# A hybrid encoder layer: another order of work inside the attention step, three transpose banks, one output bank

## The chip, the core and the metric

The kernel runs on one NeuronCore of a Trainium2 chip. The metric is the device time of one execution in microseconds (us). Names used below: PE is TensorE (matrix products and transposes, which write to PSUM banks), DVE is VectorE, ACT is ScalarE, POOL is GpSimd, and SP is SyncE, which in this kernel issues every DMA, in program order, on one queue. An engine works through its own instructions in order. Between engines, order is kept with semaphores: a `wait_ge` holds back everything behind it on that engine.

## What is computed

One layer of a hybrid encoder, for a prompt of 1024 rows and 8 short sequences of 16 rows each (128 "sample" rows). The part that the change touches is stick-breaking attention with 16 heads of 64 channels:

```python
def sb_block(qb, qpos, k, v):
    kpos = jnp.arange(k.shape[2])
    z = jnp.einsum('bhtd,bhsd->bhts', qb, k) * SB_SCALE
    mask = (kpos[None, :] < qpos[:, None])[None, None]
    log_keep = jnp.where(mask, jax.nn.log_sigmoid(-z), 0.0)
    after = lax.cumsum(log_keep, axis=3, reverse=True) - log_keep
    w = jnp.where(mask, jnp.exp(jax.nn.log_sigmoid(z) + after), 0.0)
    return jnp.einsum('bhts,bhsd->bhtd', w, v)
...
    proj = h @ w_in
...
    k_all = jnp.concatenate([past_k.astype(k.dtype), k], axis=2)
    v_all = jnp.concatenate([past_v.astype(v.dtype), v], axis=2)
    o = sb_attention(q.astype(f32), k_all.astype(f32), v_all.astype(f32), past_k.shape[2])
```

The prompt has no past; each sample sequence has 512 cached key and value rows per head.

## The kernel before

The program is a chain of stages. `stage_pairs`, the one that is changed, does the attention in 8 **turns**, one for each pair of heads. Six turns run in a loop of three passes with two turns each; the last two are written out.

A turn has 14 **double units** (`DU`), each the work of both heads on a block of 128 query rows and up to 512 keys, and two of them for the sample rows (`("s", 0)`, `("s", 1)`). The turn runs in **steps**; a double unit d passes through the engines as a pipeline:

- PE `scores` (L723 products, L729 mask; L736 to L740 for samples) into two banks `z`, in step d;
- ACT `sigmoids` (L898 `keep`, L902 `wgt`), DVE `scan` (L1003, the running product), POOL (L1048, the weights);
- PE `transposes` of the weights (L753) into a bank `tp`, and DVE copies out of it (L977, `w_t`);
- PE `values` (L767; L774 and L778 for samples) into a bank `o`, and ACT `read_o` (L912, L916).

Around this, PE has other work in each step. **fill** (L674) is the input projection of the next turn, 12 blocks of 24 products (three for each of 8 pieces, since the operands are split in a high and a low part); its 96 pieces of three are spread evenly over two slots for each step. **rows** (L693) turns a finished block of new keys or values (k0, k1, k2, v0, v1, v2), in the slot behind the one where its block ended; DVE copies it to `kv_out` (L959, L956) and SP stores it: three DMAs for a block, ten (two and eight small ones) for k2 and v2, which hold the sample rows. **cache** (L709) turns the cached keys of one sample sequence, eight in a turn, numbered 0 to 7; the samples' scores need four of them each. The keys come by `cache_k` (L596), 16 DMAs of 64 KB into the one buffer `kc`: cache 0 waits for all 16 of the first group and cache 4 for all 16 of the second, and a group may be loaded when the one before has been turned (cache 3, cache 7). `turn_o` (L786) turns the samples' output.

SP follows the same steps: in a step first the stores of rows, then those of gates and the loads of the projection's weights (`weight`, L129, 512 KB, after blocks 2, 5, 8 and 11, when DVE has split the weights that lay in the buffer), then `cache_k` or `cache_v` in the steps named in the code.

Transposes, rows, cache and `turn_o` share two `tp` banks in turn: each waits until DVE has drained the event two before it. The two `o` banks alternate in the same way.

Of the kernel before, what the change touches and what calls it, by code (L numbers as in the profile page):

```python
# [42 lines left out]
PT = SEQ // P  # L43
# [15 lines left out]
HEAD = 4  # L59
# [316 lines left out]
def double_units():  # L376


    out = []
    for t in range(PT):  # L380
        n = (t + 1) * P
        top = max(0, n - n % 512 if n % 512 else n - 512)
        out.append(("p", t, top, n - top, True, top == 0))
        if top:
            out.append(("p", t, 0, top, False, True))
        if t == 4:
            out.append(("s", 0))
    return out + [("s", 1)]


DU = double_units()
# [10 lines left out]

UNITS = [u for d in range(ND) for u in units_of(d)]
NU = len(UNITS)
STEPS = ND + 2
SLOTS = 2 * STEPS
S_AT = [d for d in range(ND) if DU[d][0] == "s"]
U_OLD = [2 * d + 1 for d in S_AT]
CACHE_AT = {1: 0, 2: 1, 3: 2, 4: 3, 8: 4, 9: 5, 10: 6, 11: 7}
TURN_AT = {S_AT[0] + 3: 0, S_AT[1] + 2: 1}  # L410

O_BANKS = [("p", t) for t in range(5)] + [("s", 0)] + [("p", t) for t in range(5, PT)] + [("s", 1)]
NO = len(O_BANKS)


# [56 lines left out]
def tp_events(last):  # L472
    ev = []
    for s in range(STEPS):
        ev += ROWS_AT[last][2 * s]
        if 0 <= s - 1 < ND:
            ev += [("w", 2 * s - 2), ("w", 2 * s - 1)]
        ev += ROWS_AT[last][2 * s + 1]
        if s in CACHE_AT:
            ev.append(("cache", CACHE_AT[s]))  # L480
        if s in TURN_AT:
            ev.append(("o", TURN_AT[s]))
    return ev


# [7 lines left out]
class Turn:  # L493
# [5 lines left out]
    def tp(self, ev):  # L499
        return HEAD + len(KV) + NTP * self.i + TP[self.last].index(ev) + 1  # L500

    def unit(self, u):
        return HEAD + NU * self.i + u + 1


def stage_pairs(nc, S, A, b0, u0, tiles, next_tiles):


    N = NH // 2
    assert NTP % 2 == 0 and NO % 2 == 0 and NU % 4 == 0 and N % 2 == 0, (NTP, NO, NU)  # L510
    with ExitStack() as ctx:
        def sb(name, shape, dt=F32):
            return ctx.enter_context(nc.sbuf_tensor(name, shape, dt))
# [27 lines left out]

        acc = [bank("acc0"), bank("acc1")]
        zb = [bank("z0"), bank("z1")]
        tp = [bank("tp0"), bank("tp1")]
        ob = [bank("o0"), bank("o1")]

        kc_in, vc_in, o_stored = sem("kc_in"), sem("vc_in"), sem("o_st")
        kv_stored = [sem(f"kv_st{n}") for n in range(2)]
# [35 lines left out]
        with nc.Block() as block:  # L584
            @block.sync
            def _(sp):
# [56 lines left out]
                for t in turns(sp.Fori):  # L643
                    for s in range(STEPS):
                        if s == 0:
                            cache_v(t, 0)
                        for ev in ROWS_AT[t.last][2 * s] + ROWS_AT[t.last][2 * s + 1]:
                            store_rows(t.i + 1, KV.index(ev), t.tp(ev))
                        for m in BLOCKS_AT[t.last][s]:
                            if m // 3 == (0 if t.last else 2):  # L650
                                store_gate(t, m % 3)
                            if m % 3 == 2:
                                weight(t, m // 3)
                        if s == 5:
                            cache_k(t.i, 1, t.tp(("cache", 3)))
                        if s == 9:
                            cache_v(t, 1)
                        if s == 12 and not t.last:
                            cache_k(t.i + 1, 0, t.tp(("cache", 7)))
                    sp.wait_ge(S.tp_drained, t.tp(("o", 1)))  # L660
                    sp.dma_start(S.d_o[ds(t.i, 1)].rearrange("a p n -> (a p) n"), o_t[:, :]).then_inc(o_stored, 16)
                for s, n in ((kv_stored[0], KV0), (kv_stored[1], KV1), (o_stored, 16), *((g, 16) for g in gate_stored)):
                    sp.wait_ge(s, DMA_HEAD + N * n)
# [2 lines left out]
            def _(pe):  # L666
# [19 lines left out]
                def turn_rows(ev, n, staged, free):  # L686
                    pe.wait_ge(S.acc_read_a, staged)
                    pe.wait_ge(S.tp_drained, free)
                    m = KV.index(ev)
                    src = stage[m % 2] if n is None else stage[STAGE_OF[m]]  # L690
                    out = tp[(m if n is None else n) % 2]
                    for r in range(3):
                        last = pe.transpose(out[:, r * P:(r + 1) * P], src[:, r * P:(r + 1) * P], S.ident[:, :])  # L693
                    last.then_inc(S.tp_done, 1)

                def rows_of(t, slot):
                    for ev in ROWS_AT[t.last][slot]:
                        turn_rows(ev, TP[t.last].index(ev), b_end(t.i, KV.index(ev)), t.tp(ev) - 2)

                def open_tp(t, ev):  # L700

                    pe.wait_ge(S.tp_drained, t.tp(ev) - 2)
                    return tp[TP[t.last].index(ev) % 2]

                def cache_t(t, b):
                    pe.wait_ge(kc_in, 512 * t.i + 256 * (b // 4 + 1))
# [49 lines left out]
                def values(t, d):  # L756
                    u = 2 * d
                    pe.wait_ge(S.tp_drained, t.tp(("w", u + 1)))
                    o = ob[o_bank(d) % 2]
                    w0, w1 = w_t[u % 4], w_t[u % 4 + 1]  # L760
                    if DU[d][0] == "p":
                        _, r, s0, n, first, final = DU[d]
                        if first:
                            pe.wait_ge(S.o_read, HEAD + NO * t.i + o_bank(d) - 1)
                        for c in range(n // P):
                            for h, w in enumerate((w0, w1)):
                                last = pe.matmul(o[64 * h:64 * h + 64, 0:P],  # L767
                                                 v_rows[t.par][:, s0 // P + c, 64 * h:64 * h + 64], w[:, c, :],
                                                 start=(first and c == 0), stop=(final and c == n // P - 1))
                                if c == n // P - 1:  # L770
                                    last.then_inc(S.av_done, 1)
                        return
                    pe.wait_ge(S.o_read, HEAD + NO * t.i + o_bank(d) - 1)
                    pe.matmul(o[:, 0:P], w0[:, 0, :], v_rows[t.par][:, PT, :], start=True, stop=False).then_inc(S.av_done, 1)  # L774
                    pe.wait_ge(vc_in, 128 * t.i + 64 * (DU[d][1] + 1))
                    for c in range(4):
                        for b in range(4):
                            last = pe.matmul(o[32 * b:32 * b + 32, 0:P], w1[:, c, 32 * b:32 * b + 32],  # L778
                                             vc[:, b, :, c, :], start=False, stop=(c == 3))
                    last.then_inc(S.av_done, 1)  # L780
# [17 lines left out]
                for t in turns(pe.Fori):  # L798
                    for s in range(STEPS):
                        if s < ND:  # L800
                            scores(t, s)
                        fill(t, 2 * s)
                        rows_of(t, 2 * s)
                        if 0 <= s - 2 < ND:
                            values(t, s - 2)
                        if 0 <= s - 1 < ND:
                            transposes(t, s - 1)
                        fill(t, 2 * s + 1)
                        rows_of(t, 2 * s + 1)
                        if s in CACHE_AT:  # L810
                            cache_t(t, CACHE_AT[s])
                        if s in TURN_AT:
                            turn_o(t, TURN_AT[s])

            @block.scalar
            def _(act):
# [88 lines left out]
                def read_o(t, d):  # L905
# [1 line left out]
                    if o_bank(d) == 0:  # L907
                        act.wait_ge(o_stored, DMA_HEAD + 16 * t.i)
                    kind, r = DU[d][:2]
                    src = ob[o_bank(d) % 2]  # L910
                    if kind == "p":
                        act.activation(o_t[:, r * P:(r + 1) * P], src[:, 0:P], ACT.Copy).then_inc(S.o_read, 1)  # L912
                    else:
# [8 lines left out]
                for t in turns(act.Fori):  # L922
                    for s in range(STEPS):
                        if s < ND:
                            sigmoids(t, 2 * s)
                            sigmoids(t, 2 * s + 1)
                        if 0 <= s - 2 < ND and (DU[s - 2][0] == "s" or DU[s - 2][5]):
                            read_o(t, s - 2)
                        for m in BLOCKS_AT[t.last][s]:
                            if t.last:  # L930
                                last_block(t, m)
# [6 lines left out]
            def _(dve):  # L938
# [21 lines left out]

                def drain(t, ev):

                    src = tp[TP[t.last].index(ev) % 2]
                    kind, x = ev
                    if kind in "kv":
                        drain_rows(t.i + 1, 1 - t.par, ev, src, t.tp(ev))
# [49 lines left out]
                for t in turns(dve.Fori):  # L1016
                    for s in range(STEPS):
                        if s < ND:
                            scan(t, 2 * s)
                        for ev in ROWS_AT[t.last][2 * s]:  # L1020
                            drain(t, ev)
                        if s < ND:
                            scan(t, 2 * s + 1)
                        if 0 <= s - 1 < ND:
                            drain(t, ("w", 2 * s - 2))
                            drain(t, ("w", 2 * s - 1))
                        for ev in ROWS_AT[t.last][2 * s + 1]:
                            drain(t, ev)
                        if s in CACHE_AT:
                            drain(t, ("cache", CACHE_AT[s]))  # L1030
                        if s in TURN_AT:
                            drain(t, ("o", TURN_AT[s]))
                        for m in BLOCKS_AT[t.last][s]:
                            if not t.last and m // 3 in (0, 3):
                                low(stage[STAGE_OF[m]], "kvgq"[m // 3], m % 3, 1 - t.par, b_end(t.i, m))
# [1662 lines left out]
```

## Time and profile before

| | |
|---|---|
| median of 3 runs | 2816.05 us (2813.18 to 2821.95) |
| the profiled execution: its time | 2819.61 us |
| its span, first to last instruction | 2817.9 us |
| mean granted TensorE clock | 0.968 of full |
| busy share of the span: PE, DVE, ACT, POOL | 95%, 54%, 30%, 13% |

The span is what the rows of the trace add up to; the profiled execution lies 3.6 us above the median. Of the span, `stage_pairs` takes from about 38 to 852 us, and the turns begin at 79.6 us. In rows of a timeline each line is a run of like instructions: start, duration, engine, line of the code, operation, tiles, shape, count, and in brackets how long the engine was idle before and what released it. Starts of two rows of one engine give the time that the first took with its share of hand-over.

### The profile page before, as it was taken

The page shows a single profiled execution, that of the slowest core. Times are in us where ns is not written, and L with a number is a line of the kernel's source. Part 1 is how long each engine was busy: PE and PEld are TensorE (multiplying, and loading weights), DVE is VectorE, ACT ScalarE, POOL GpSimd, SP SyncE. Part 2 cuts the span into 40 slices and gives each one's busy share as a digit, 9 for nine tenths or more (in the row PEclk, how much of TensorE's full clock was granted, in tenths as well). Part 3 has the DMA queues.
Part 4 walks back from the last instruction along what each step waited for, and adds up shares of the span by engine and source line. Part 5 has one row for each costly group of instructions (what it writes and reads, how often), then busy time and mean ns, then how long its engine had stood idle before and what let it go on. Part 6 is the DMA issues. An engine that isn't in the chain of part 4 may idle for free. (4 is left out here: it accounts for less than half of the span.)

```text
span 2817.9 us, 48052 instructions
## 1 busy us (share of the span) xinstructions
PE 2665.3 (95%) x17088; PEld 2511.3 (89%) x17088; DVE 1518.5 (54%) x2581; ACT 853.0 (30%) x1566; POOL 365.1 (13%) x327
## 2 busy tenths in 40 slices
PE   6999999999987999999979999999999999999798
PEld 6888888887867989999979999899999999999697
DVE  4565655665563766675653343444444444444745
ACT  4443434333332433433341112211111111111533
POOL 0232322322230111111100002100000000000300
PEclk8999999999997999999989999999999999999799
DMA  5444344465432242435345333311111111111012
GB/s 139 95 83 83 98 92 93 88 85 82 90 74 46 32 95 32 96 33 76 51 166 196 138 104 121 131 45 40 43 45 37 45 43 39 45 37 45 29 37 93
DMA packets 331854, 214.31 MB, mean 76 GB/s; under 512 B 117828, under 2 KB 312216, under 8 KB 331672
## 3 DMA queue, kind: packets, MB, share of 16 engines
q1 hardware_dynamic: 331672, 211.98, 32.4%
q8 instruction: 102, 1.67, 0.3%
q14 instruction: 80, 0.66, 0.1%
HBM read 164.51 MB, written 47.41 MB: 75 GB/s over the span
## 5 line engine op out<-in xcount | busy, mean ns | idle before, releaser
L136 ACT ACTIVATE w_hi<-w_raw 128x1024 fp32r<-128x1024 f32 x171 | 180.6, 1057 | 806.8 <-PE f_acc L159 449.4
L159 PE MATMUL f_acc<-operand_hi,w_hi 128*128 128x384 f32 x1056 | 354.1, 335 | 0.0
L159 PE MATMUL f_acc<-operand_lo,w_hi 128*128 128x384 f32 x1056 | 353.5, 335 | 0.0
L159 PE MATMUL f_acc<-operand_hi,w_lo 128*128 128x384 f32 x1056 | 353.5, 335 | 0.0
L1048 POOL TENSOR_TENSOR wgt<-wgt,left 128x128 f32<-128x128 f32 (+2 forms) x224 | 227.5, 1027 | 596.0 <-DVE left L1003 367.0
L674 PE MATMUL acc<-operand_hi,w_hi 128*128 128x384 f32 x792 | 289.3, 365 | 5.5 <-PEq L209 5.5
L143 DVE TENSOR_TENSOR w_lo<-w_raw,w_hi 128x1024 fp32r<-128x1024 f32 x171 | 211.6, 1238 | 151.1 <-ACT w_hi L136 150.0
L159 PE MATMUL sacc<-operand_hi,w_hi 128*128 128x384 f32 x768 | 268.5, 350 | 4.6 <-DVE w_lo L143 3.1
L674 PE MATMUL acc<-operand_hi,w_lo 128*128 128x384 f32 x792 | 268.3, 339 | 0.0
L674 PE MATMUL acc<-operand_lo,w_hi 128*128 128x384 f32 x792 | 267.8, 338 | 0.0
L1003 DVE TENSOR_TENSOR_SCAN left<-keep,left 128x128 f32<-128x128 f32 (+2 forms) x224 | 220.9, 1011 | 74.9 <-ACT keep L898 70.8
L159 PE MATMUL sacc<-operand_lo,w_hi 128*128 128x384 f32 x768 | 260.4, 339 | 0.0
L159 PE MATMUL sacc<-operand_hi,w_lo 128*128 128x384 f32 x768 | 260.0, 339 | 0.0
L159 PEld LDWEIGHTS f_acc<-operand_hi,w_hi 128*128 128x128 f32 x1056 | 199.0, 188 | 0.3 <-issue 0.3
L159 PEld LDWEIGHTS f_acc<-operand_lo,w_hi 128*128 128x128 f32 x1056 | 198.8, 188 | 0.3 <-issue 0.3
L159 PEld LDWEIGHTS f_acc<-operand_hi,w_lo 128*128 128x128 f32 x1056 | 198.8, 188 | 0.0
L2323 DVE TENSOR_TENSOR x_t<-x_t,f_acc 128x384 f32<-128x384 f32 x264 | 142.8, 552 | 94.9 <-PE f_acc L2192 94.9
L2192 PE MATMUL f_acc<-f_act_hi,w_hi 128*128 128x384 f32 x528 | 180.4, 342 | 4.8 <-issue 3.9
L2192 PE MATMUL f_acc<-f_act_lo,w_hi 128*128 128x384 f32 x528 | 179.8, 341 | 0.0
L2192 PE MATMUL f_acc<-f_act_hi,w_lo 128*128 128x384 f32 x528 | 179.8, 340 | 0.0
L674 PEld LDWEIGHTS acc<-operand_hi,w_hi 128*128 128x128 f32 x792 | 150.8, 190 | 32.4 <-issue 26.7
L898 ACT ACTIVATE keep<-z 128x128 f32<-128x128 f32 (+2 forms) x224 | 109.3, 488 | 216.6 <-PE z L729 108.9
(335 smaller groups left out, 5311.2 us busy)
## 6 DMA issues: line engine op xcount, KB each, us to landing
w_raw<-in_w_in SPq DMA_DIRECT2D x65, 512.0 KB, 9.0
k_cache<-in_cache_k SPq DMA_DIRECT2D x256, 64.0 KB, 2.1
v_cache<-in_cache_v SPq DMA_DIRECT2D x64, 256.0 KB, 5.2
w_raw<-in_w_gate SPq DMA_DIRECT2D x22, 512.0 KB, 3.8
w_raw<-in_w_up SPq DMA_DIRECT2D x22, 512.0 KB, 3.9
w_raw<-in_w_down SPq DMA_DIRECT2D x22, 512.0 KB, 3.7
s_gate_a<-gate SPq DMA_DIRECT2D x24, 192.0 KB, 2.0
s_o<-o_t SPq DMA_DIRECT2D x8, 576.0 KB, 10.4
```

The source lines that it names most:

```text
L136: act.activation(S.w_hi[u0 % 2][:, :], S.raw[u0 % 2][:, :], ACT.Copy).then_inc(S.hi_done, 1)
L143: dve.tensor_tensor(S.w_lo[u0 % 2][:, :], S.raw[u0 % 2][:, :], S.w_hi[u0 % 2][:, :].bitcast(F32), ALU.subtract).then_inc(S.lo_done, 1)
L159: last = pe.matmul(acc[:, 0:RBN], w[:, k, :], a[:, k, rows], start=(n == 0), stop=(n == 3 * kts - 1 and more is None))
L674: last = pe.matmul(a[:, 0:RBN], w[:, k, :], x[:, k, rows], start=(k == 0 and n == 0), stop=(k == KT - 1 and n == 2))
L898: act.activation(keep[u % 2][:, 0:n], zb[u % 2][:, 0:n], ACT.Sigmoid, scale=-SB_SCALE)\
L1003: dve.tensor_tensor_scan(rev(lf, c0, c1), rev(k, 0, n), rev(k, 0, n), lf[:, c1:c1 + 1], ALU.mult, ALU.bypass).then_inc(S.p_done, 1)
L1048: pool.tensor_tensor(w[:, 0:n], w[:, 0:n], left[left_of(u)][:, c0 + 1:c1 + 1], ALU.mult)\
L2192: last = pe.matmul(a[:, 0:RBN], w[:, k, (d % 4) * P:(d % 4 + 1) * P], r[:, k, rb_cols(rb)], start=(m == 0), stop=(m == 5))
L2323: ins = dve.tensor_tensor(x[:, d, rb_cols(rb)], x[:, d, rb_cols(rb)], acc[slot("down", n)][:, 0:RBN], ALU.add)
```

## The change

The same products are computed. Inside the step their order is another, and a turn has 17 steps for 16: `values` now come three steps behind the scores, directly behind the `scores` of the step; cache and `turn_o` follow; then both slots of fill with their rows, as one stretch; the transposes of the step before stand last. The second sample unit comes two places earlier. Cache 0 to 3 stand in steps 0 to 3 (before: 1 to 4), cache 4 to 7 in steps 7 to 10 (before: 8 to 11). There are three `tp` banks, so that an event waits for the one three before it, and a single `o` bank, so that the values of a new block of rows wait until ACT has read the last. SP issues the second `cache_k` in step 4 (before: 5), ahead of the stores of v0.

```diff
-        if t == 4:
-            out.append(("s", 0))
-    return out + [("s", 1)]
+        if t in (4, 6):
+            out.append(("s", (t - 4) // 2))
+    return out
...
-STEPS = ND + 2
+LAG = 3
+STEPS = ND + LAG
...
-CACHE_AT = {1: 0, 2: 1, 3: 2, 4: 3, 8: 4, 9: 5, 10: 6, 11: 7}
-TURN_AT = {S_AT[0] + 3: 0, S_AT[1] + 2: 1}
+CACHE_AT = {0: 0, 1: 1, 2: 2, 3: 3, 7: 4, 8: 5, 9: 6, 10: 7}
+TURN_AT = {d + LAG + 1: j for j, d in enumerate(S_AT)}
...
+    def bank_free(self, ev):
+
+        return self.tp(ev) - (3 if TP[self.last].index(ev) >= 2 else 2)
...
-        tp = [bank("tp0"), bank("tp1")]
-        ob = [bank("o0"), bank("o1")]
+        tp = [bank("tp0"), bank("tp1"), bank("tp2")]
+        ob = bank("o")
...
-                        if s == 5:
+                        if s == 4:
                             cache_k(t.i, 1, t.tp(("cache", 3)))
...
                     sp.wait_ge(S.tp_drained, t.tp(("o", 1)))
+                    sp.wait_ge(S.o_read, HEAD + NO * (t.i + 1))
...
-                            pe.wait_ge(S.o_read, HEAD + NO * t.i + o_bank(d) - 1)
+                            pe.wait_ge(S.o_read, HEAD + NO * t.i + o_bank(d))
...
                     for s in range(STEPS):
                         if s < ND:
                             scores(t, s)
-                        fill(t, 2 * s)
-                        rows_of(t, 2 * s)
-                        if 0 <= s - 2 < ND:
-                            values(t, s - 2)
-                        if 0 <= s - 1 < ND:
-                            transposes(t, s - 1)
-                        fill(t, 2 * s + 1)
-                        rows_of(t, 2 * s + 1)
+                        if 0 <= s - LAG < ND:
+                            values(t, s - LAG)
                         if s in CACHE_AT:
                             cache_t(t, CACHE_AT[s])
                         if s in TURN_AT:
                             turn_o(t, TURN_AT[s])
+                        fill(t, 2 * s)
+                        rows_of(t, 2 * s)
+                        fill(t, 2 * s + 1)
+                        rows_of(t, 2 * s + 1)
+                        if 0 <= s - 1 < ND:
+                            transposes(t, s - 1)
...
                         if s < ND:
                             scan(t, 2 * s)
-                        for ev in ROWS_AT[t.last][2 * s]:
-                            drain(t, ev)
-                        if s < ND:
-                            scan(t, 2 * s + 1)
-                        if 0 <= s - 1 < ND:
-                            drain(t, ("w", 2 * s - 2))
-                            drain(t, ("w", 2 * s - 1))
-                        for ev in ROWS_AT[t.last][2 * s + 1]:
-                            drain(t, ev)
                         if s in CACHE_AT:
                             drain(t, ("cache", CACHE_AT[s]))
                         if s in TURN_AT:
                             drain(t, ("o", TURN_AT[s]))
+                        if s < ND:
+                            scan(t, 2 * s + 1)
+                        for ev in ROWS_AT[t.last][2 * s] + ROWS_AT[t.last][2 * s + 1]:
+                            drain(t, ev)
+                        if 0 <= s - 1 < ND:
+                            drain(t, ("w", 2 * s - 2))
+                            drain(t, ("w", 2 * s - 1))
```

On SP, in the middle of a turn (the turn that is written out; L614 and L618 store rows, L129 loads weights, L596 loads cached keys), the order before:

```order
L129 DMA w_raw<-in_w_in 128x8x128 [waits w_lo_done]
L614 DMA out_new_k_prompt<-kv_out 128x2x64 [waits tp_drained]
L614 DMA out_new_k_prompt<-kv_out 128x2x64
L618 DMA out_new_k_sample<-kv_out 16x2x64 x8
L614 DMA out_new_v_prompt<-kv_out 128x2x64 [waits tp_drained]
L614 DMA out_new_v_prompt<-kv_out 128x2x64 x2
L596 DMA k_cache<-in_cache_k 128x2x64 [waits tp_done]
L596 DMA k_cache<-in_cache_k 128x2x64 x15
```

and the same place of the changed program, whose lines are numbered five higher (L619, L623, L601):

```order
L619 DMA out_new_k_prompt<-kv_out 128x2x64 [waits tp_drained]
L619 DMA out_new_k_prompt<-kv_out 128x2x64
L623 DMA out_new_k_sample<-kv_out 16x2x64 x8
L129 DMA w_raw<-in_w_in 128x8x128 [waits w_lo_done]
L601 DMA k_cache<-in_cache_k 128x2x64 [waits tp_done]
L601 DMA k_cache<-in_cache_k 128x2x64 x15
L619 DMA out_new_v_prompt<-kv_out 128x2x64 [waits tp_drained]
L619 DMA out_new_v_prompt<-kv_out 128x2x64 x2
```

The weight load moved from ahead of the ten stores of k2 to directly ahead of the cached keys, and the stores of v0 moved behind them. (Block 2 of the fill ends in step 3 before and in step 4 now, since the same 96 pieces lie over 17 steps; k2 is turned in the second half of step 4 now, in the first half before.)

On PE, before, around cache 4, which ends step 8 (L693 rows v2, L774 and L778 values of the first sample unit, L753 transposes, L674 nine products of fill):

```order
L693 MATMUL tp<-ident,qkv_stage 128x128 x3
L774 MATMUL o<-v_rows,w_t 128x128
L778 MATMUL o<-v_cache,w_t 32x128 x16
L753 MATMUL tp<-ident,wgt 128x128 x4
L674 MATMUL acc<-operand_hi,w_hi 128x384
...
L709 MATMUL tp<-ident,k_cache 128x128 x4
```

and in the changed program, where cache 4 (L715) stands near the start of step 7 (L759 transposes of step 6, L729 and L735 scores, L773 values, L680 fill):

```order
L759 MATMUL tp<-ident,wgt 128x128 x8
L729 MATMUL z<-k_hi,q_hi 128x256 x2
L729 MATMUL z<-k_hi,q_lo 128x256 x2
L729 MATMUL z<-k_lo,q_hi 128x256 x2
L735 MATMUL z<-mask_prompt,ident_bf 128x128 x2
L773 MATMUL o<-w_t,v_rows 64x128 x2
L715 MATMUL tp<-ident,k_cache 128x128 x4
L680 MATMUL acc<-operand_hi,w_hi 128x384
```

Scores and values now stand side by side, the fill stands in one piece, and cache 4 has moved ahead by all of step 8 and most of step 7.

## Rows read from the trace of the kernel before

**Rows 1.** One turn by engine: busy us (count), PE clock, DMA share, GB/s

```profile
79.60:176.01 96.41, 94.69 (x745) 80.63 (x744) 59.06 (x85) 38.98 (x92) 28.20 (x28) 1.00 0.46 91
```

**Rows 2.** PE's waits, 70 to 840 us: total us, times, longest

```profile
PE tp L753 <- DVE kv_out L956: 6.9, 7, 1.0
PE tp L693 <- ACT qkv_stage L829: 5.3, 2, 5.0
PE tp L709 <- DVE w_t L977: 3.6, 7, 1.1
```

**Rows 3.** Timeline of PE, end of the second turn and steps 4 to 8 of the third

```profile
265.27 0.42 PE L674 MATMUL acc<-operand_hi,w_hi 128*128 128x384 f32 x1
...
268.47 0.38 PE L774 MATMUL o<-v_rows,w_t 128*128 128x128 f32 x2
...
299.14 0.49 PE L693 MATMUL tp<-ident,qkv_stage 128*128 128x128 f32 x3
...
300.36 1.14 PE L753 MATMUL tp<-ident,wgt 128*128 128x128 f32 x8
301.26 0.42 PE L674 MATMUL acc<-operand_hi,w_hi 128*128 128x384 f32 x1
...
302.93 0.60 PE L709 MATMUL tp<-ident,k_cache 128*128 128x128 f32 x4
303.46 0.50 PE L723 MATMUL z<-k_hi,q_hi 64*128 64x512 f32 x2
...
304.35 0.44 PE L674 MATMUL acc<-operand_hi,w_hi 128*128 128x384 f32 x1
...
306.13 1.09 PE L767 MATMUL o<-w_t,v_rows 128*64 128x128 f32 x16
...
309.33 0.39 PE L736 MATMUL z<-k_new,q_diag 128*128 128x128 f32 x2
...
310.70 0.44 PE L674 MATMUL acc<-operand_hi,w_hi 128*128 128x384 f32 x1
...
329.15 0.60 PE L709 MATMUL tp<-ident,k_cache 128*128 128x128 f32 x4
```

**Rows 4.** Timeline of SP in the same turn, from the stores of k2

```profile
300.96 1.96 SPq L614 DMA_DIRECT2D out_new_k_prompt<-kv_out  x2
303.10 3.85 SPq L618 DMA_DIRECT2D out_new_k_sample<-kv_out  x8
...
312.18 9.43 SPq L596 DMA_DIRECT2D k_cache<-in_cache_k  x16
```

**Rows 5.** DMA issues by line: count, KB each, median us to landing

```profile
k_cache<-in_cache_k SPq DMA_DIRECT2D x256, 64.0 KB, 2.1
```

**Rows 6.** Timeline of SP, first key group for the next turn: first, second, last of seven

```profile
156.87 16.70 SPq L596 DMA_DIRECT2D k_cache<-in_cache_k  x16
...
251.88 0.41 SPq L129 DMA_DIRECT2D w_raw<-in_w_in  x1
252.53 11.12 SPq L596 DMA_DIRECT2D k_cache<-in_cache_k  x16
...
746.64 12.87 SPq L596 DMA_DIRECT2D k_cache<-in_cache_k  x16
```

**Rows 7.** Windows behind two idle stretches of PE, columns as in rows 1

```profile
274.50:277.00 2.50, 2.50 (x13) 2.38 (x14) 0.93 (x1) 1.31 (x2) 0.00 (x0) 0.50 0.17 22
685.40:688.50 3.10, 3.09 (x18) 2.43 (x18) 3.10 (x4) 2.19 (x5) 1.09 (x1) 0.50 0.10 27
688.50:690.00 1.50, 1.50 (x7) 1.50 (x6) 1.50 (x3) 0.00 (x0) 0.38 (x1) 0.50 0.57 131
```

**Rows 8.** Timeline of ACT: the sigmoids of one step, and a late read

```profile
304.45 0.60 ACT L898 ACTIVATE keep<-z 128x512 f32<-128x512 f32 x1 [3.67 <-PE z L723]
...
305.90 0.61 ACT L902 ACTIVATE wgt<-z 128x512 f32<-128x512 f32 x1
...
684.31 0.28 ACT L912 ACTIVATE o_t<-o 128x128 f32<-128x128 f32 x1 [9.73 <-DMA s_o<-o_t]
```

More of the change, by code:

```diff
@@ L408 @@
 U_OLD = [2 * d + 1 for d in S_AT]
-CACHE_AT = {1: 0, 2: 1, 3: 2, 4: 3, 8: 4, 9: 5, 10: 6, 11: 7}
-TURN_AT = {S_AT[0] + 3: 0, S_AT[1] + 2: 1}
-O_BANKS = [("p", t) for t in range(5)] + [("s", 0)] + [("p", t) for t in range(5, PT)] + [("s", 1)]
+CACHE_AT = {0: 0, 1: 1, 2: 2, 3: 3, 7: 4, 8: 5, 9: 6, 10: 7}
+TURN_AT = {d + LAG + 1: j for j, d in enumerate(S_AT)}
+O_BANKS = [("p", t) for t in range(5)] + [("s", 0), ("p", 5), ("p", 6), ("s", 1), ("p", 7)]
 NO = len(O_BANKS)
@@ L474, in tp_events @@
     for s in range(STEPS):
-        ev += ROWS_AT[last][2 * s]
-        if 0 <= s - 1 < ND:
-            ev += [("w", 2 * s - 2), ("w", 2 * s - 1)]
-        ev += ROWS_AT[last][2 * s + 1]
         if s in CACHE_AT:
@@ L482, in tp_events @@
             ev.append(("o", TURN_AT[s]))
+        ev += ROWS_AT[last][2 * s]
+        ev += ROWS_AT[last][2 * s + 1]
+        if 0 <= s - 1 < ND:
+            ev += [("w", 2 * s - 2), ("w", 2 * s - 1)]
     return ev
@@ L509, in stage_pairs @@
     N = NH // 2
-    assert NTP % 2 == 0 and NO % 2 == 0 and NU % 4 == 0 and N % 2 == 0, (NTP, NO, NU)
+    assert NTP % 3 == 2 and NO % 2 == 0 and NU % 4 == 0 and N % 2 == 0, (NTP, NO, NU)
     with ExitStack() as ctx:
@@ L690, in turn_rows @@
                     src = stage[m % 2] if n is None else stage[STAGE_OF[m]]
-                    out = tp[(m if n is None else n) % 2]
+                    out = tp[m % 2 if n is None else n % 3]
                     for r in range(3):
@@ L697, in rows_of @@
                     for ev in ROWS_AT[t.last][slot]:
-                        turn_rows(ev, TP[t.last].index(ev), b_end(t.i, KV.index(ev)), t.tp(ev) - 2)
+                        turn_rows(ev, TP[t.last].index(ev), b_end(t.i, KV.index(ev)), t.bank_free(ev))
                 def open_tp(t, ev):
-                    pe.wait_ge(S.tp_drained, t.tp(ev) - 2)
-                    return tp[TP[t.last].index(ev) % 2]
+                    pe.wait_ge(S.tp_drained, t.bank_free(ev))
+                    return tp[TP[t.last].index(ev) % 3]
                 def cache_t(t, b):
@@ L758, in values @@
                     pe.wait_ge(S.tp_drained, t.tp(("w", u + 1)))
-                    o = ob[o_bank(d) % 2]
+                    o = ob
                     w0, w1 = w_t[u % 4], w_t[u % 4 + 1]
@@ L772, in values @@
                         return
-                    pe.wait_ge(S.o_read, HEAD + NO * t.i + o_bank(d) - 1)
+                    pe.wait_ge(S.o_read, HEAD + NO * t.i + o_bank(d))
                     pe.matmul(o[:, 0:P], w0[:, 0, :], v_rows[t.par][:, PT, :], start=True, stop=False).then_inc(S.av_done, 1)
@@ L909, in read_o @@
                     kind, r = DU[d][:2]
-                    src = ob[o_bank(d) % 2]
+                    src = ob
                     if kind == "p":
@@ L926, in _ @@
                             sigmoids(t, 2 * s + 1)
-                        if 0 <= s - 2 < ND and (DU[s - 2][0] == "s" or DU[s - 2][5]):
-                            read_o(t, s - 2)
+                        if 0 <= s - LAG < ND and (DU[s - LAG][0] == "s" or DU[s - LAG][5]):
+                            read_o(t, s - LAG)
                         for m in BLOCKS_AT[t.last][s]:
@@ L961, in drain @@
                 def drain(t, ev):
-                    src = tp[TP[t.last].index(ev) % 2]
+                    src = tp[TP[t.last].index(ev) % 3]
                     kind, x = ev
@@ L1019, in _ @@
                             scan(t, 2 * s)
-                        for ev in ROWS_AT[t.last][2 * s]:
-                            drain(t, ev)
-                        if s < ND:
-                            scan(t, 2 * s + 1)
-                        if 0 <= s - 1 < ND:
-                            drain(t, ("w", 2 * s - 2))
-                            drain(t, ("w", 2 * s - 1))
-                        for ev in ROWS_AT[t.last][2 * s + 1]:
-                            drain(t, ev)
                         if s in CACHE_AT:
@@ L1032, in _ @@
                             drain(t, ("o", TURN_AT[s]))
+                        if s < ND:
+                            scan(t, 2 * s + 1)
+                        for ev in ROWS_AT[t.last][2 * s] + ROWS_AT[t.last][2 * s + 1]:
+                            drain(t, ev)
+                        if 0 <= s - 1 < ND:
+                            drain(t, ("w", 2 * s - 2))
+                            drain(t, ("w", 2 * s - 1))
                         for m in BLOCKS_AT[t.last][s]:
```

## The prediction

> **What bounds the kernel now.** I read the busy time by turn first, then PE's list of waits, then the timelines of PE and of SP through one turn. In the first turn PE is busy 94.69 of 96.41 us, DVE 59.06, ACT 38.98, POOL 28.20 [rows 1]: in this stage TensorE has next to no room, and the others follow it. The reader is to see in the list of waits how little there is to win by taking waits away: the transposes that wait for DVE to empty the bank with v2 (6.9 us in 7 turns), a wait for ACT in two turns (5.3) and cache turns that wait for a drained bank (3.6) [rows 2]. What remains is PE's own work, and the cost of cutting it in pieces. The time can thus fall by little. Whether it rises depends on what no engine waits for today: the DMA queue. In the timeline of SP the second group of cached keys is issued from 312.18 to 321.61 [rows 4], and PE turns cache 4 only at 329.15 [rows 3]: the queue runs some 6 us ahead of its user, landing included.
>
> **What the change takes away.** With three `tp` banks an event waits for the drain three before it. Behind rows v2 come two transposes, whose banks were drained in the step before, so the 6.9 us go; the 3.6 us before cache turns go in the same way. The 5.3 us come from ACT: once it waited 9.73 us for the stored output of the turn before [rows 8] and PE then ran at half clock for 4.6 us [rows 7]. Values come a step later now, so ACT reaches that read about 5 us later and waits half as long; but with one `o` bank the next values wait for that read. Of 5.3 and the 2.3 that the clock cost I count 5 as won. Sum: 15.5 us.
>
> **What the order costs or saves PE.** Fill in one piece of 18 products takes 3.20 us (265.27 to 268.47); in two pieces it takes 1.78 (304.35 to 306.13, values behind it) and 1.67 (301.26 to 302.93, a transpose behind it) [rows 3]. One piece saves 0.25 us. Two new neighbourhoods take some of it back: values directly behind scores, for which the trace has no row, and scores behind transposes, for which 302.93 to 303.46 (0.53 for four transposes, where eight take 0.90 [rows 3]) suggests 0.1. I take 0.13 a step: near the middle of 0 (all given back) and 0.25. Twelve steps in each of 8 turns have this form: 12.5 us won, between 0 and 24. The 17th step holds no new work; its values and fill were in the other steps.
>
> **What moves: the load of the second key group.** This carries the forecast. SP issues `cache_k` behind the ten stores of k2 and the weight load; before, the weight load lay ahead of k2 and the stores of v0 behind. Count from R, the moment when PE starts the rows of k2 in step 4.
>
> On SP: the first store of k2 is issued 1.8 us after R (299.14 [rows 3], 300.96 [rows 4]). Ten stores take 5.0 us: eight at 3.85, and two at the 0.59 that each of the 16 loads takes (9.43 / 16) [rows 4]. The weight load adds 0.65 (251.88 to 252.53) [rows 6]; it also waits for DVE's split of the last weights, which is done by about R + 4, so that is covered by the stores. The 16 loads: alone they take 9.43 us to issue [rows 4], directly behind a weight load between 11.12 and 16.70 in seven cases, the last of them 12.87 [rows 6]. The new place is directly behind a weight load; I take 12.9. The last lands 2.1 us from its issue [rows 5], about 1.6 after the run ends. Sum: R + 22.0.
>
> On PE: rows 0.5 and eight transposes 0.9; step 5: scores 0.9, values (12) 0.8, 15 products of fill at 3.20 / 18 = 2.7, rows v0 0.5, two transposes 0.2; step 6: sample scores 1.4 (309.33 to 310.70), values (16) 1.1, fill 3.2, transposes 0.9; step 7: scores (256 wide) 0.6, values (4) 0.3 [rows 3]. PE stands at cache 4 at R + 14.0; before, it was R + 30.0 (299.14 to 329.15).
>
> So PE waits 8.0 us in each of the 7 turns that turn rows; the last turn has none and loads early enough. Behind this wait stand PE's fill, rows v1 and transposes of step 7, then on DVE the drain of cache 4 and the second scan, and with them ACT and POOL: nothing covers it. Bounds: 4.5 if the loads take 9.43, 12.8 if they take 16.70 and the stores 6.0 as from 300.96 to 306.95 [rows 4].
>
> The Trainium skill (DMA: Bandwidth & Descriptors, section Queues, rings and completion order) says that each DMA engine consumes descriptors in ring order, and that what SP issues goes through one row of rings. By that rule the 1 MB of keys stands behind the 512 KB of weights: the sum by it is 2863, and without it 2829 (the second case below). The seven long loads against the short one agree with it.
>
> After such a wait PE restarts at half clock: 0.50 for at least 2.5 us behind the turn of the loop, for 3.1 + 1.5 us behind the 5 us wait for ACT [rows 7]. Half of 4.6 us is lost: 2.3 a turn (1.3 at the low end). Together 7 x (8.0 + 2.3) = 72 us.
>
> **The first key group** of the next turn was issued 19.1 us before that turn starts (156.87 [rows 6], 176.01 [rows 1]). In the new order block 8 ends later in the turn, and the weight split behind it stands behind two drains more; I estimate 16 us before. Cache 0 stands right behind the first scores now, 0.6 us into the turn. The load needs 12.9 + 1.6 = 14.5 us and has 16.6; with the 16.70 load it is 1.7 late. I add 3 us in all (0 to 10).
>
> **Edits that cost nothing.** One `o` bank: values of a new block of rows wait for ACT's read of the last. ACT ends its four sigmoids 3.1 us after the scores start (303.46 [rows 3], 305.90 + 0.61 [rows 8]) and reads for 0.28; a step is about 5.5 us, so the read is done 2 us before the next step's values. If it were not, each of the ten blocks in a turn would cost what it lacks. Scans behind the cache drain on DVE: POOL has until the end of the next step. SP's new wait before the store of the output: that read is done before the weight split that SP waits for anyway.
>
> **Sum.** 72 + 3 - 15.5 - 12.5 = +47 us: 2819.6 becomes 2867 for an execution like the profiled one, which lay 3.6 us over the median, and the median 2816 becomes 2863.
>
> **The rivals.**
> 1. *The weights do not lengthen the load.* Wait 4.5 and 1.3 for the clock: 7 x 5.8 = 41, less 28: +13, 2829. For it: the store run ahead is shorter than the gates' in the seven cases. Against: in all seven the load directly behind weights was longer.
> 2. *The load is in time, and the kernel is faster.* Then only the gains stand: 2788. It decides when wait and clock together fall below 28 / 7 = 4.0 us a turn, that is when the keys land less than about 2.7 us after PE needs them. For it: SP's slack of 6 us before. Against: PE's need comes 16 us earlier (30.0 to 14.0), the first load only some 5.6 (R + 13.0 to R + 7.4).
> 3. *Worse*: loads near 16.70, cache 0 late as well: 7 x (12.8 + 2.6) + 10 - 28 = +90, 2906.
> 4. *It cancels*: waits near 3 us against 28 us won, within 8 us of before.
>
> **Chances.** Forecast (2845 to 2885) 0.55; first rival 0.17; faster 0.11; worse 0.11; cancels 0.06. 0.3% is 8.4 us, about what a measurement of this kernel can tell from no change. Faster 0.11, same 0.06, slower 0.83. The range must leave out no more than 2 in 10: from just under the first rival, 2822, to 2900, most of the way to the worse case.
>
> **What would show it.** PE's list of waits in the changed profile: a wait of cache turns (L715) for the DMA of `k_cache` of some 8 us, seven times, one to a turn, at half clock behind it; the v2 wait gone; fill in pieces of 18 products at 3.2 us; `k_cache` issued directly behind `w_raw` in 11 to 17 us; turns of about 104 us for 96. Wrong would be: cache 4 released by PE's own order, the wait for L715 under 3 us, or a new wait of values for `o_t`, which the ACT rows exclude.

## The result, and the profile after

The changed kernel takes 2856.5 us, median of 4 runs (2852.9 to 2860.8), beside 2819.0 for the kernel before on the same chip: a ratio of 1.0128 [1.0111, 1.0144], some 36 us slower (in square brackets behind a ratio stands its 95% interval). The profiled execution took 2855.96 us where that of before took 2819.61: +36 for the +47 that were forecast.

PE's waits in the eight turns, 70 to 890 us, in full (total us, times, longest us; for before see [rows 2]):

```profile
PE tp L715 <- DMA k_cache<-in_cache_k: 62.0, 7, 12.9
PE z L729 <- issue: 2.1, 2, 1.2
PE z L729 <- ACT wgt L908: 0.8, 2, 0.4
PE o L773 <- DVE w_t L983: 0.2, 1, 0.2
```

All three waits of [rows 2] are gone. One line of size stands in their place: seven waits of a cache turn for its keys, 8.9 us each on the mean. The timeline of PE in the first of these turns, from the rows of k2 to the fill behind cache 4:

```profile
105.61 0.49 PE L699 MATMUL tp<-ident,qkv_stage 128*128 128x128 f32 x3
...
119.06 0.29 PE L735 MATMUL z<-mask_prompt,ident_bf 128*128 128x128 bf16 x2
119.28 0.44 PE L773 MATMUL o<-w_t,v_rows 128*64 128x128 f32 x4
125.54 1.12 PE L715 MATMUL tp<-ident,k_cache 128*128 128x128 f32 x4 [5.83 <-DMA k_cache<-in_cache_k]
126.31 0.67 PE L680 MATMUL acc<-operand_hi,w_hi 128*128 128x384 f32 x1
126.78 0.52 PE L680 MATMUL acc<-operand_lo,w_hi 128*128 128x384 f32 x1
```

The four transposes of cache 4 take 1.12 us where they took 0.60 [rows 3], and the second fill product starts 0.47 behind the first. Windows of PE show why: the whole first turn, the wait, the stretch behind it, and the seventh turn, where the wait is 12.6 us (columns as in [rows 1]):

```profile
80.91:182.03 101.12, 94.98 (x745) 83.26 (x744) 60.87 (x87) 38.73 (x92) 26.30 (x28) 0.97 0.43 87
119.28:125.50 6.22, 0.44 (x6) 0.20 (x4) 0.94 (x2) 1.21 (x4) 0.64 (x1) 0.80 0.52 119
125.50:128.90 3.40, 3.36 (x12) 3.36 (x13) 1.35 (x2) 0.00 (x0) 0.64 (x1) 0.50 0.17 39
703.30:810.62 107.32, 94.53 (x745) 82.95 (x745) 61.07 (x87) 37.49 (x91) 26.26 (x28) 0.94 0.53 82
```

While PE waits, DVE, ACT and POOL have next to nothing to do either: nothing covers the wait. Behind it the granted clock is 0.50, the level of 1.2 GHz, for some 3.4 us. The timeline of SP before the wait says what was late:

```profile
106.95 0.93 SPq L619 DMA_DIRECT2D out_new_k_prompt<-kv_out  x2
108.06 3.84 SPq L623 DMA_DIRECT2D out_new_k_sample<-kv_out  x8
112.21 0.41 SPq L129 DMA_DIRECT2D w_raw<-in_w_in  x1
112.87 10.78 SPq L601 DMA_DIRECT2D k_cache<-in_cache_k  x16
```

Ten stores and the weight load stand ahead of the keys. The last load goes out at 123.65; PE reads the keys 1.9 us later, and came to them at 119.65 (119.28 and the 0.37 that four such products take where the next row follows at once, as in the first experiment below).

### The profile page after: what moved, and what is told of

It is laid out like the page before. It is cut to its first block and busy times, and to the rows that moved or that the text cites. A ratio compares the mean times of both kernels' runs of the same rounds, so it can differ in the third digit from the quotient of the medians.

```text
span 2854.2 us, 48024 instructions
## 1 busy us (share of the span) xinstructions
PE 2660.2 (93%) x17088; PEld 2528.6 (89%) x17088; DVE 1529.5 (54%) x2581; ACT 852.1 (30%) x1566; POOL 348.2 (12%) x327
## 5 line engine op out<-in xcount | busy, mean ns | idle before, releaser
L680 PE MATMUL acc<-operand_hi,w_hi 128*128 128x384 f32 x792 | 286.4, 362 | 5.5 <-PEq L209 5.5
L1052 POOL TENSOR_TENSOR wgt<-wgt,left 128x128 f32<-128x128 f32 (+2 forms) x224 | 210.7, 946 | 650.5 <-DVE left L1009 468.5
L680 PE MATMUL acc<-operand_hi,w_lo 128*128 128x384 f32 x792 | 271.2, 342 | 0.0
L680 PE MATMUL acc<-operand_lo,w_hi 128*128 128x384 f32 x792 | 271.1, 342 | 0.0
L1009 DVE TENSOR_TENSOR_SCAN left<-keep,left 128x128 f32<-128x128 f32 (+2 forms) x224 | 241.5, 1091 | 40.9 <-ACT keep L904 38.5
L680 PEld LDWEIGHTS acc<-operand_hi,w_hi 128*128 128x128 f32 x792 | 153.7, 194 | 16.9 <-issue 11.2
```

Of the source, the lines that this page charges most:

```text
L680: last = pe.matmul(a[:, 0:RBN], w[:, k, :], x[:, k, rows], start=(k == 0 and n == 0), stop=(k == KT - 1 and n == 2))
L1009: dve.tensor_tensor_scan(rev(lf, c0, c1), rev(k, 0, n), rev(k, 0, n), lf[:, c1:c1 + 1], ALU.mult, ALU.bypass).then_inc(S.p_done, 1)
L1052: pool.tensor_tensor(w[:, 0:n], w[:, 0:n], left[left_of(u)][:, c0 + 1:c1 + 1], ALU.mult)\
```

## The experiments

Of each run the median is given, with the kernel before measured on the same chip (2820.97 us for the first four runs, 2819.41 for the last two).

**The keys ahead of the stores.** If the waits are all of the loss, the load need only be issued earlier: on SP alone, `cache_k` goes ahead of the stores of k2 and of the weight load, in the same step 4.

```diff
+                        if s == 4:
+                            cache_k(t.i, 1, t.tp(("cache", 3)))
                         for ev in ROWS_AT[t.last][2 * s] + ROWS_AT[t.last][2 * s + 1]:
                             store_rows(t.i + 1, KV.index(ev), t.tp(ev))
...
-                        if s == 4:
-                            cache_k(t.i, 1, t.tp(("cache", 3)))
```

> The changed kernel, with the second group of cached keys issued at the head of step 4, ahead of the stores of k2 and of the weight load. Theory A (the loss is the late load alone): the wait of cache 4 for the keys goes (62.0 us in 7 turns) and with it the half-clock stretches behind it (about 13 us); the time is about 2782 us, ratio to before near 0.987. Rival B (the new order on PE, the later values or the single output bank cost something themselves, and the DMA wait only stands in front of it): other waits come up on PE, and the time stays above 2810, ratio 0.997 or more.

Measured: 2782.3 us (2778.9 to 2789.4), ratio 0.9875 [0.9855, 0.9894]: faster than before, and some 74 us faster than the change as it was made. The timeline of SP in the third turn:

```profile
288.79 8.76 SPq L601 DMA_DIRECT2D k_cache<-in_cache_k  x16
297.80 0.97 SPq L619 DMA_DIRECT2D out_new_k_prompt<-kv_out  x2
298.96 4.59 SPq L623 DMA_DIRECT2D out_new_k_sample<-kv_out  x8
303.87 0.41 SPq L129 DMA_DIRECT2D w_raw<-in_w_in  x1
```

and that of PE at cache 4 of that turn:

```profile
305.11 0.44 PE L773 MATMUL o<-w_t,v_rows 128*64 128x128 f32 x4
305.48 0.66 PE L715 MATMUL tp<-ident,k_cache 128*128 128x128 f32 x4
305.90 0.42 PE L680 MATMUL acc<-operand_hi,w_hi 128*128 128x384 f32 x1
```

The last keys are issued at 297.55, 7.9 us before PE wants them, and PE goes from values to transposes to fill with no wait. Its list of waits holds nothing of `k_cache`, and one line that is new:

```profile
PE tp L715 <- DVE kv_out L962: 3.4, 2, 1.8
```

In the sixth and the seventh turn a cache turn waits 1.6 and 1.8 us for DVE, which just before had waited 3.5 and 3.7 us for stores of v; these stand behind the keys and the weights in the queue. Otherwise PE is full; the first turn is

```profile
79.92:173.20 93.28, 92.96 (x745) 81.38 (x744) 60.86 (x87) 38.73 (x92) 26.31 (x28) 1.00 0.47 94
```

So the late second key group is the whole loss, and without it the change gains. The spans differ by 2854.2 - 2777.4 = 76.8 us: 62.0 of waits, and 14.8 of all else. Most of that is PE's busy time: with the same products it is 14.5 us longer in the seven turns of the changed kernel than here (94.98 for 92.96 in the first), 2.1 a turn, as the half clock makes it: 0.50 for 3 us or more behind each of the seven waits.

**Stores first, weights behind.** The prediction charged the delay to two things: that the weights lengthen the load, or (its first rival) that it is only late by its place in the queue. Here the keys stand behind the ten stores but ahead of the weight load.

```diff
                         for ev in ROWS_AT[t.last][2 * s] + ROWS_AT[t.last][2 * s + 1]:
                             store_rows(t.i + 1, KV.index(ev), t.tp(ev))
+                        if s == 4:
+                            cache_k(t.i, 1, t.tp(("cache", 3)))
                         for m in BLOCKS_AT[t.last][s]:
```

> The changed kernel, with the weight load moved from ahead of the second key group to behind it; the stores of k2 stay ahead. Theory A (the 512 KB ahead in the queue lengthen the load): the 16 loads take about 9.4 us to issue instead of 10.8 to 18.2, the wait of cache 4 falls from 8.9 to about 4.5 us a turn, and the time is about 2825 us, ratio near 1.002. Rival C (the weights add only their own issue, 0.65 us): the loads still take 13 us or so, the wait is about 8.2, the time about 2851, ratio 1.011.

Measured: 2820.8 us (10 runs), ratio 1.0003 [0.9991, 1.0016]. PE's waits and SP's third turn:

```profile
PE tp L715 <- DMA k_cache<-in_cache_k: 24.5, 7, 4.3
```

```profile
306.95 3.85 SPq L623 DMA_DIRECT2D out_new_k_sample<-kv_out  x8
311.05 10.26 SPq L601 DMA_DIRECT2D k_cache<-in_cache_k  x16
321.63 0.37 SPq L129 DMA_DIRECT2D w_raw<-in_w_in  x1
```

In the seven turns the 16 loads take 8.31 to 10.26 us to issue, 9.5 on the mean; in the changed kernel, behind the weights, 10.78 to 18.20, 14.0 on the mean. With the 0.66 from the weight load to the keys (112.21 to 112.87) that is 5.2 a turn, 36 in seven, and the waits fell by 62.0 - 24.5 = 37.5. So of the 62 us of waits about three fifths come from the weight load standing ahead, two fifths from the place behind the stores. The first rival, in which weights don't lengthen a load, is refuted.

**The banks without the order.** The kernel before with three `tp` banks and one `o` bank, and nothing else.

```diff
-        tp = [bank("tp0"), bank("tp1")]
-        ob = [bank("o0"), bank("o1")]
+        tp = [bank("tp0"), bank("tp1"), bank("tp2")]
+        ob = bank("o")
...
-                    pe.wait_ge(S.tp_drained, t.tp(ev) - 2)
-                    return tp[TP[t.last].index(ev) % 2]
+                    pe.wait_ge(S.tp_drained, t.bank_free(ev))
+                    return tp[TP[t.last].index(ev) % 3]
```

> The kernel before, in its own order, with three transpose banks and one output bank alone. Theory A: the waits of transposes behind rows v2 (6.9 us) and of cache turns (3.6 us) go, the single output bank costs nothing: about 10 us less, ratio near 0.9965. Rival D: values of a new block wait for ACT's read of the last, as they stand before the sigmoids of the step are through: a new wait of values for o_t of 0.5 us or more for each of ten blocks in a turn, 40 us or more, ratio 1.01 or above.

Measured: 2805.0 us, ratio 0.9943 [0.9927, 0.996]; the turns end 15.4 us earlier (the next stage's first work on PE at 838.0 instead of 853.4). All of PE's waits in the turns, and its first and seventh turn:

```profile
PE tp L697 <- ACT qkv_stage L833: 5.0, 1, 5.0
PE z L727 <- DVE q_lo L948: 4.9, 2, 2.5
PE z L727 <- ACT wgt L906: 1.5, 2, 0.7
```

```profile
80.56:175.59 95.03, 94.31 (x747) 80.62 (x746) 58.88 (x85) 38.99 (x92) 28.21 (x28) 1.00 0.46 92
653.73:756.10 102.37, 97.33 (x745) 83.05 (x744) 59.45 (x87) 37.26 (x91) 28.21 (x28) 0.97 0.54 86
```

The waits for drained banks (6.9 and 3.6 in [rows 2]) are gone, no wait of values for `o_t` has come, and the late read of ACT still costs the seventh turn some 8 us: 5.0 of wait, and 97.33 of busy time for 94.31.

**Two banks in the new order.** The first experiment's kernel with two `tp` banks for three.

```diff
-        return self.tp(ev) - (3 if TP[self.last].index(ev) >= 2 else 2)
+        return self.tp(ev) - 2
...
-        tp = [bank("tp0"), bank("tp1"), bank("tp2")]
+        tp = [bank("tp0"), bank("tp1")]
```

> The same as the run with the keys first, but with two transpose banks instead of three (one is left unused). Theory A (the third bank carries part of the gain): rows k0, k2, v0 and v2 now stand directly ahead of two transposes, the second of which waits for the drain of the rows, about 1 us each, four times in 7 turns: 20 to 30 us more than the run with the keys first. Rival E (DVE drains in time, the banks do not matter): within 5 us of it.

Measured: 2809.2 us (7 runs), ratio 0.9964 [0.9952, 0.9975], 27 more than with three. PE's longest waits:

```profile
PE tp L759 <- DVE kv_out L962: 15.9, 14, 2.3
PE tp L759 <- DVE kv_out L965: 6.7, 14, 0.7
```

Rows and transposes now follow each other directly, so the third bank is worth 27 us in this order, for 15 in the old one (there together with the single `o` bank).

**The fill cut again.** The first experiment's kernel with half of a step's fill between scores and values, so that no piece has 18 products.

```diff
                             scores(t, s)
+                        fill(t, 2 * s)
                         if 0 <= s - LAG < ND:
                             values(t, s - LAG)
...
-                        fill(t, 2 * s)
```

> The run with the keys first, but with the first half of the fill put back between the scores and the values, so that the step has two pieces of fill again. Theory A (one piece of fill saves about 0.13 us a step net, as summed in the prediction): 10 to 25 us more than the run with the keys first (2782.29), about 2797, ratio near 0.992. Rival F (scores next to values cost as much as the cut saves): within 5 us of 2782. No step's work differs, and no wait on PE should come up.

Measured: 2795.2 us, ratio 0.9922 [0.9901, 0.9943], 13 more than uncut. PE's list shows no new wait in the turns; with the same products PE is busy longer, 94.75 us in the first turn for 92.96:

```profile
80.10:175.09 94.99, 94.75 (x745) 80.99 (x745) 59.76 (x87) 39.20 (x92) 26.26 (x28) 1.00 0.46 92
```

The timeline of a step shows only the pieces:

```profile
106.42 0.50 PE L729 MATMUL z<-k_hi,q_hi 64*128 64x512 f32 x2
...
107.31 0.44 PE L680 MATMUL acc<-operand_hi,w_hi 128*128 128x384 f32 x1
...
109.09 0.88 PE L773 MATMUL o<-w_t,v_rows 128*64 128x128 f32 x12
109.90 0.44 PE L680 MATMUL acc<-operand_hi,w_hi 128*128 128x384 f32 x1
```

Nine products take 1.78 us, as in [rows 3].

**Values two steps behind.** The first experiment's kernel with the old distance of values, and thus with 16 steps in a turn.

```diff
-LAG = 3
+LAG = 2
```

> The run with the keys first, with the values two steps behind the scores instead of three (and 16 steps in place of 17, as this follows from it). Theory A (the third step is what lets DVE drain the weights while PE does something else): values stand about 1 us behind the transposes that feed them, while two drains of 0.64 us and their hand-over lie between, so that PE waits 0.3 to 0.7 us in most of 14 steps: 25 to 60 us more than the run with the keys first, ratio 0.996 to 1.01. Rival G (the drains are hidden behind the scores): within 8 us of 2782.

Measured: 2826.3 us (10 runs), ratio 1.0021 [1.0009, 1.0032], 44 more. Part of it is seen in PE's waits:

```profile
PE o L773 <- DVE w_t L983: 21.3, 38, 1.1
PE tp L715 <- DMA k_cache<-in_cache_k: 6.4, 2, 3.3
PE o L773 <- ACT o_t L918: 6.1, 3, 4.7
```

Values directly behind scores need weights that DVE has just copied: 38 short waits. With the third step of distance they are gone, so it is a condition of the new order, not an addition to it. The 44 holds more than these 33.8 us: in the first three turns PE's busy time, too, is 0.9 to 1.0 us longer than in the first experiment. What makes up the rest stays open.

## Why the prediction was right, point by point

**The place and the cause** were right: PE waits for the second key group, once in each of seven turns, with half clock behind, and nothing else of size. Cache 4 was to come 14.0 us behind the rows of k2; they start at 105.61 in the first turn, so 119.65 is 14.04. The seven turns are 101.0 to 108.7 us long, 104.2 on the mean, for the 104 that were named as a sign.

**The size of the wait.** 8.0 a turn was forecast, 8.9 measured (5.8 to 12.9). In the first turn the first store came 1.3 us behind the rows of k2, not 1.8. The load behind the weights took 14.0 us on the mean, not 12.9: its two longest, 18.20 and 17.87, in the last two of the seven turns, lie above the 16.70 that served as the far end [rows 6]. In the five turns before these two the loads took 12.4 on the mean and the waits 7.3, in these two the waits are 12.9 and 12.6: that the mean lies so near the 8.0 is in part luck. The rule of the Trainium skill (DMA: Bandwidth & Descriptors, section Queues, rings and completion order), that a DMA engine consumes descriptors in ring order, agrees with the two orders of the same DMAs: 14.0 us for the keys behind the weights, 9.5 ahead of them.

**The clock** was put at 2.3 a turn and is 2.1: the 14.5 us of PE's busy time, over seven turns. Wait and clock together came to 62.0 + 14.5 = 76.5 us for the 72 of the sum. That a restart at half clock follows an idle stretch at the turn of the loop holds only for the first of two such places (last section).

**The first key group** was to add 3: no row shows a wait of cache 0 in the changed kernel, so it added nothing. What was charged here and what was missed above cancel to 1.5 us, which is luck.

**The gains** are the term that was mis-sized. 28 us were forecast; the first experiment shows them alone: 35 by its ratio (2820.97 x 0.0125), 40.5 by the spans, 36.2 by the moment when PE starts the next stage. This moment in the kernel before, with the banks alone, with the keys first, and in the changed kernel:

```profile
853.42 1.14 PE L1077 MATMUL dt_rows<-ident,v_rows 32*128 32x32 f32 x9 [14.18 <-PEq L584]
838.02 1.13 PE L1081 MATMUL dt_rows<-ident,v_rows 32*128 32x32 f32 x9 [13.72 <-PEq L588]
817.24 1.14 PE L1081 MATMUL dt_rows<-ident,v_rows 32*128 32x32 f32 x9 [13.85 <-PEq L589]
891.32 1.14 PE L1081 MATMUL dt_rows<-ident,v_rows 32*128 32x32 f32 x9 [13.87 <-PEq L589]
```

Two more lines of PE's waits in the kernel before, and the seventh turn with the keys first, help to divide the 36.2:

```profile
PE tp L753 <- DVE kv_out L959: 0.6, 1, 0.6
PE z L723 <- DVE q_lo L944: 5.4, 2, 2.7
```

```profile
641.51:736.57 95.06, 92.97 (x746) 81.42 (x745) 60.78 (x87) 37.44 (x91) 26.29 (x28) 1.00 0.61 92
```

- Banks: 853.4 - 838.0 = 15.4, forecast 10.5. The two waits that were counted make up the 10.5; a third, of 0.6, was left out. Another 4.1 is PE's busy time, which falls with the same products (94.69 to 94.31 in the first turn); why it does was not tested.
- The late read of ACT and the clock behind it: forecast 5, on the reckoning that part of it would stay. With the banks alone it costs the seventh turn 8.0, 5.0 of wait and 3.0 of busy time; in the new order nothing of it is left.
- The order: forecast 12.5. PE's busy time in the first turn falls from 94.31 to 92.96 us; over the eight turns, without what half clock adds in two of them, it is 10.9. Cutting the fill again costs 13, so the long pieces bear it, as was said.
- The turn of the loop: not forecast. The wait for `q_lo`, 5.4 us in the kernel before, stands in no row of the prediction; from the banks alone to the new order 2.8 of it go, and with them 1.5 of half clock.
- The waits of cache turns for `kv_out`: not forecast, 3.4 us lost.

These come to 35.4; the rest is in the start of the first turn and in short waits.

**Where the sum went wrong** is thus the gains, 36 us for 28, while the loss came out as it was put: 891.3 - 817.2 = 74.1 us, or 76.8 by the spans, for 75. That the forecast of 2863 lies only 6.5 us above the median owes 3 us to its base, the 2816 of the first three runs, for the 2819.0 of the comparison.

**The rivals.** The price of the second, 2788, is what the first experiment gives: 2782. The point at which it was to decide, wait and clock together at 28 / 7 = 4.0 us a turn, was set too low, by the same gains: with the keys ahead of the weights alone the waits are 3.5 a turn, and 2815.7 - 2777.4 - 24.5 = 13.8 us of span stand behind them, 2.0 a turn. That is 5.5 a turn, and the kernel stands level with before, as the fourth rival had it at waits near 3 us.

## What to carry to other kernels

Whoever moves a consumer earlier should list what stands ahead of its load in the DMA queue, and move the load by as much as the consumer: here the consumer moved 16 us and the load some 6, and 11 DMAs that nobody waited for stood ahead of 16 that PE did. What is put behind has its own user in turn: with the keys first PE waits 3.4 us for copies that waited for stores. A change that looks lost may only lack that: with the keys issued first, the same order is 1.25% faster than before instead of 1.28% slower. The waits that a step of order takes away or adds can be summed from the trace before it is made, if no line of the list is left out; the cost of a row of short pieces on a full engine (13 us for cutting 18 products in two) stands on no list of waits and has to be read from neighbouring starts, or from the busy time of a turn.

## What was not expected of the hardware

At the turn of the loop PE sat idle for 2.69 us in the kernel before, with the short output turn last in the loop, and the granted clock was 0.50 behind it [rows 7]. The second such place, two turns later, has 2.66 us, and there the clock behind it was full. In the first experiment's kernel, with a long fill last, the first place has 1.01 us, and a window behind it full clock. The place in the kernel before, then in the first experiment's:

```profile
274.46 0.48 PE L723 MATMUL z<-k_hi,q_hi 64*128 64x128 f32 x2 [2.69 <-DVE q_lo L944]
267.15 0.33 PE L729 MATMUL z<-k_hi,q_hi 64*128 64x128 f32 x2 [1.01 <-issue]
```

```profile
267.15:269.65 2.50, 2.50 (x21) 2.43 (x22) 1.51 (x2) 1.87 (x4) 0.00 (x0) 1.00 0.03 10
```

With the fill cut in two (the fifth experiment) the two places have 1.65 and 1.57 us. That a long fill covers what the loop's turn takes is only argued; no run tells it apart from the wait for DVE's `q_lo` that the trace names there before.

The 16 loads of keys behind one weight load took 10.8 to 18.2 us, though the queue and the shapes are the same each time. What makes the last two long was not tried, but it is no matter of the new order alone: in these two turns the DMA engines are busy for 0.52 and 0.53 of the time, in the five before for 0.39 to 0.43, with no more bytes moved in a second, and in the kernel before the same two turns have 0.59 and 0.55 for 0.40 to 0.46. The late read of ACT before, the waits for `kv_out` with the keys first, and the two waits for keys with the values two steps behind all lie in these two turns.
